# Filter stage of a two-layer backbone: modulation in slots of the last two units, tap directions summed and subtracted by the matmul, sums of squares on TensorE, stores by ScalarE

### What is the reference?

```python
def hyena_filter_spectrum(L, p):
    ...
    h = jnp.sin(fq[0] * (z @ w1 + b1))
    h = jnp.sin(fq[1] * (h @ w2 + b2))
    h = (h @ p['hy_f_w3']).reshape(L, 2, HY_ORDER, D_HY)
    h = h * jnp.exp(-t * deltas)[:, None, None, :]
    h_f, h_b = h[:, 0], h[:, 1]
    h_full = jnp.concatenate([h_f, jnp.zeros((1, HY_ORDER, D_HY), F32), h_b[1:][::-1]], axis=0)
    h_full = h_full / (jnp.sum(jnp.abs(h_full), axis=0, keepdims=True) + NORM_EPS)
    return jnp.fft.rfft(h_full, axis=0)

def trunk_layer(x, cond, p, ...):
    mod = jax.nn.silu(cond) @ p['w_ada'] + p['b_ada']
    shift, scale, gate = jnp.split(mod[:, None, :], 3, axis=-1)
    h = rms_norm(x, p['norm_g']) * (1.0 + scale) + shift
    ...
```

### Which lines change?

`w3` gets a third form: GpSimd computes the sum of the two directions' weights and their difference, so the matmul yields sum and difference of the directions; VectorE applies the decay and writes `both`, and the first column, which has no reverse direction, is written over from a small extra matmul (`first`). The absolute sum becomes ScalarE's absolute values of sum and difference and VectorE's maximum with accumulation (`magnitude`); |f| + |b| is the larger of |f + b| and |f - b|. The squares of `x` are summed over partitions by TensorE, `x` tile by tile, accumulating in PSUM, not first added on GpSimd. The 16 modulation steps (32 reductions) leave the prologue and stand in five slots of units 1 and 2 and eleven of unit 3. In the prologue the even transposes of a channel tile follow the matmuls of the next. Stores of the spectrum, the split matrices, the norms and the prompt's spectrum are issued by ScalarE. The copy of `x` to `x_state` and that of the condition move from the prologue to slot 2 of unit 0.

```diff
+    MODS = {at: i for i, at in enumerate([(1, 14), (1, 16), (2, 0), (2, 14), (2, 16)]
+                                         + [(3, s) for s in (0, 2, 3, 5, 6, 8, 9, 11, 13, 14, 16)])}
...
-        w3 = ph.sb("w3", [P, CT, 2, P])
-        w3s = ph.sb("w3s", [P, CT, 2, P], F32R)
+        w3 = ph.sb("w3", [P, 2, CT, P])
+        w3s = ph.sb("w3s", [P, 3, CT, P], F32R)
         decay = ph.sb("decay", [P, 2, NT])
-        taps = ph.sb("taps", [P, 2, 2, NT])
+        xb = ph.sb("xb", [P, 4, NT])
...
-        junk = ph.sb("junk", [P, 2, TS], mybir.dt.bfloat16)
+        once = [ph.sb(f"once{i}", [P, FOLD + 1]) for i in range(2)]
+        w3c = once[0][:, 0:BR].rearrange("p (c m) -> p c m", c=CT)
...
+        araw = ph.sb("araw", [P, D_MODEL])
+        hpo = ph.sb("hpo", [P, 3, BR])
...
+        s_ain = (S["ain0"], S["ain1"])
+        araws = (araw[:], decay[:, 0, 0:D_MODEL])
...
+        bufs = (both[:, 2, 1], xb[:, 0], xb[:, 1], xb[:, 2], xb[:, 3], spare)
+        xs = bufs + bufs[1:3]
+        condb = xb[:, 2:4].rearrange("p a n -> p (a n)")[:, 0:2 * D_MODEL].rearrange("p (a n) -> p a n", a=2)
+        waste = draw[:].rearrange("p a k n -> p (a k n)")
+        first = ps[:, 5, 16:16 + 2 * CT]
...
+        def ada_place(i):
+
+            return (0, i) if i < 4 else (i % 2 == 0, i // 2 + 2 if i % 2 else i // 2 - 2)
...
                 def load_ada(i):
-                    if i >= 3:
-                        sp.wait_ge(S["ada"], 2 * (i - 2))
-                    sp.dma_start(araw[:, i % 3], A["w_ada_first"][i]).then_inc(s_ain[i % 3], 16)
+                    if i == 4:
+                        sp.wait_ge(S["taps"], 2 * CT * NU)
+                    elif i:
+                        sp.wait_ge(S["ada"], 2 * i if i < 4 else 2 * (i - 1))
+                    b, _ = ada_place(i)
+                    sp.dma_start(araws[b], A["w_ada_first"][i]).then_inc(s_ain[b], 16)
...
                 def load_x(k):
                     if k >= 6:
-                        sp.wait_ge(S["xadd"], k - 5)
+                        sp.wait_ge(S["xmm"], k - 4)
                     sp.dma_start(xs[k], A["x"][:, k]).then_inc(s_xin[k], 16)
-                def store_spectrum(m):
-                    l, o, t = m // NS // 2, m // NS % 2, F_ORDER[m % NS]
-                    src, sem = hout[:, m % 2, :], s_st[m % 2]
-                    sp.wait_ge(S["hout"], m + 1)
-                    if t == 16:
-                        sp.dma_start(H_dram[l, o, 0, :, 2, :], src).then_inc(sem, 32)
-                    elif t % 2 == 0:
-                        sp.dma_start(H_dram[l, o, t // 2, :, 0, :], src).then_inc(sem, 32)
-                    else:
-                        sp.dma_start(H_dram[l, o, t // 2, :, 1, :], src).then_inc(sem, 32)
-
-                sp.dma_start(condb, A["cond"].to_broadcast([P, 2, D_MODEL])).then_inc(S["cond"], 16)
...
-                for k in range(6):
+                for k in range(3):
                     load_x(k)
-                load_ada(2)
                 load_w3(0)
+                for k in range(3, 6):
+                    load_x(k)
                 for u in range(2):
                     load_decay(u)
+                for k in range(6, KD):
+                    load_x(k)
                 sp.dma_start(sgn[:], A["sgn"]).then_inc(S["in"], 16)
...
+                sp.wait_ge(S["xmm"], KD)
+                sp.dma_start(condb, A["cond"].to_broadcast([P, 2, D_MODEL])).then_inc(S["cond"], 16)
+                load_ada(0)
+                for u in range(2, CT + 2):
                     load_decay(u)
-                    for i in range(9 + 2 * (u - 2), 11 + 2 * (u - 2)):
-                        load_ada(i)
-                for i in range(13, NA):
-                    load_ada(i)
-                for u in range(CT, CT + 2):
-                    load_decay(u)
-                sp.dma_start(x_state[0], A["x"]).then_inc(S["x"], 16)
...
-                        if m:
-                            store_spectrum(m - 1)
...
-                        if n == 0:
-                            keep_parts(m)
...
+                        if m == 2:
+                            sp.wait_ge(S["scond"], 1)
+                            sp.dma_start(cond_kept, condb).then_inc(S["cst"], 16)
+                            sp.dma_start(x_state[0], A["x"]).then_inc(S["x"], 16)
+                        if (n, s) == (2, 11):
+                            load_ada(4)
+                        if (n, s) in MODS:
+                            j = MODS[n, s] + (1 if MODS[n, s] < 3 else 2)
+                            if j < NA:
+                                load_ada(j)
...
+                def network(i):
...
+                def squares_sum(k):
+
+                    pe.wait_ge(S["xsq"], k + 1)
+                    for i in range(NT // P):
+                        last = pe.matmul(ps[:, 5, i:i + 1], xs[k][:, i * P:(i + 1) * P], ones[:, 0:1],
+                                         start=(k == 0 and i == 0), stop=(k == KD - 1), skip_group_check=True)
+                    last.then_inc(S["xmm"], 1)
...
+                        for c in range(CT):
+                            for i, x in enumerate(hid[n // 2]):
+                                last = pe.matmul(first[:, 2 * c:2 * c + 2], w3s[:, 1, c, :], x[:, 0:TS + 1:TS],
+                                                 start=(i == 0), stop=(i == 1))
+                        last.then_inc(S["f0"], 1)
...
                         for c in range(3):
-                            last = pe.matmul(pre[:, c, :], w3s[:, ct, d, :], x[:, c * CH:(c + 1) * CH],
+                            last = pe.matmul(pre[:, c, :], w3s[:, 2 * d, ct, :], x[:, c * CH:(c + 1) * CH],
...
+                network(0)
+                for k in range(2):
+                    squares_sum(k)
+                network(1)
+                for k in range(2, KD):
+                    squares_sum(k)
                 pe.wait_ge(S["dup"], 96)
                 for ct in range(CT):
                     for d in range(2):
                         hidden_to_taps(0, ct, d)
-                for ct in range(CT):
-                    for f in (0, 2, 4):
-                        turn(0, ct, f)
+                    if ct:
+                        for f in (0, 2, 4):
+                            turn(0, ct - 1, f)
+                for f in (0, 2, 4):
+                    turn(0, CT - 1, f)
...
-                for i in range(2):
-                    modulation(i)
...
+                    low = slice(HY_FFN, P)
+                    dve.tensor_tensor(w3s[low, 0], w3c[low], w3s[low, 0].bitcast(F32), ALU.subtract)
+                    dve.tensor_tensor(w3s[low, 1:3], w3[low], w3s[low, 1:3].bitcast(F32), ALU.subtract
                                       ).then_inc(S["w3l"], 1)
...
+                        if n:
+                            dve.wait_ge(S["fold"], 2 * folded(n - 1, ct, 3) + 2)
+                            dve.wait_ge(S["tr"], group(n - 1, ct, 4) + 1)
+                            dve.wait_ge(S["abs"], u - CT + 1)
+                        elif ct == 0:
+                            dve.wait_ge(S["lo"], 1)
+                        elif ct == 2:
+                            dve.wait_ge(S["xmm"], KD)
+                    dve.tensor_tensor(both[:, ct, d, :].rearrange("p (c n) -> p c n", c=3), pre,
                                       decay[:, u % 2, :].rearrange("p (c n) -> p c n", c=3), ALU.mult
                                       ).then_inc(S["taps"], 1)
+                    if d == 1:
+
+                        dve.wait_ge(S["taps"], 2 * u + 2)
+                        dve.wait_ge(S["f0"], n + 1)
+                        dve.tensor_copy(both[:, ct, :, 0:TS + 1:TS],
+                                        first[:, 2 * ct:2 * ct + 2].unsqueeze(1).to_broadcast([P, 2, 2])
+                                        ).then_inc(S["fix"], 1)
+
+                def magnitude(n, ct):
+
+                    u = n * CT + ct
...
+                        if 2 * u + st:
+                            dve.wait_ge(S["l1"], 2 * u + st)
+                        dve.scalar_tensor_tensor(out=a[:, cols], in0=a[:, cols], scalar=1.0, in1=b[:, cols], op0=ALU.mult,
+                                                 op1=ALU.max, accum_out=l1[:, n % 2, ct, st:st + 1]).then_inc(S["l1"], 1)
...
+                def modulation(i):
+
+                    if i == 0:
+                        dve.wait_ge(S["scond"], 1)
+                        dve.wait_ge(S["dl"], NS)
+                    b, turn = ada_place(i)
+                    dve.wait_ge(s_ain[b], 16 * turn + 16)
+                    for st in range(2):
+                        if 2 * i + st:
+                            dve.wait_ge(S["ada"], 2 * i + st)
+                        dve.tensor_tensor_reduce(waste, araws[b], condb[:, st], 1.0, 0.0, ALU.mult, ALU.add,
+                                                 modn[:, i, st:st + 1]).then_inc(S["ada"], 1)
...
-                for i in range(2, 6):
-                    modulation(i)
```

(152 more changed lines are left out.)

99 lines of the change are left out of this document (20 added, 79 removed).

### What did one profiled run look like?

How to read it: one execution, slowest core, us unless ns; L and a number is a source line. 1 busy time by engine, 2 the same in 40 slices (tenths; PEclk the granted TensorE clock), 3 DMA queues, 4 the chain that set the end, 5 groups by cost and what they waited for, 6 DMA issues and landing times. The chain is left out here.

```text
span 3625.7 us, 48034 instructions
## 1 busy us (share of the span) xinstructions
PE 3282.8 (91%) x18198; PEld 3057.4 (84%) x18198; DVE 1843.0 (51%) x2355; ACT 1082.4 (30%) x1714; POOL 791.9 (22%) x393
## 2 busy tenths in 40 slices
PE   2588899899999999988999899999999999889999
PEld 1366699889889999966899797988989999867999
DVE  7767342444544573268552332544543762288451
ACT  2244342434434112122211332444442112122221
POOL 3223121221221111122122231122121211122123
PEclk6688999999999999999999899999999999999999
DMA  6466634324422443366544523342423433466534
GB/s 207 151 206 195 213 131 130 117 89 122 129 87 91 153 159 133 127 227 212 181 161 145 179 100 116 117 125 92 122 93 117 156 138 139 146 224 203 178 134 171
DMA packets 222805, 536.29 MB, mean 148 GB/s; under 512 B 37748, under 2 KB 95861, under 8 KB 221206
## 3 DMA queue, kind: packets, MB, share of 16 engines
q1 hardware_dynamic: 215670, 507.95, 41.9%
q10 hardware_dynamic: 6912, 25.17, 2.6%
HBM read 397.80 MB, written 162.28 MB: 154 GB/s over the span
## 5 line engine op out<-in xcount | busy, mean ns | idle before, releaser
L2156 PE MATMUL ps<-hh,w_high 128*128 128x384 f32 x1152 | 409.3, 355 | 5.5 <-ACT attn_fout L2307 4.4
L2156 PE MATMUL ps<-hh,w_low 128*128 128x384 f32 x1152 | 390.0, 339 | 0.0
L2156 PE MATMUL ps<-hl,w_high 128*128 128x384 f32 x1152 | 388.4, 337 | 0.0
L1377 PE MATMUL ps<-hh,w_high 128*128 128x384 f32 x1344 | 310.5, 338 | 7.2 <-PEq L116 7.2
L1377 PE MATMUL ps<-hl,w_high 128*128 128x384 f32 x1344 | 306.2, 335 | 0.0
L1377 PE MATMUL ps<-hh,w_low 128*128 128x384 f32 x1344 | 306.0, 335 | 0.0
L2486 DVE TENSOR_TENSOR attn_wl<-ps,attn_wh 128x512 fp32r<-128x512 f32 (+2 forms) x200 | 117.4, 587 | 291.3 <-ACT attn_wh L2343 291.3
L2466 DVE TENSOR_REDUCE attn_nmax<-ps 128x1 f32<-128x1280 f32 x144 | 195.3, 1356 | 135.7 <-PE ps L2179 135.6
L1377 PEld LDWEIGHTS ps<-hh,w_high 128*128 128x128 f32 x1344 | 239.9, 188 | 11.7 <-POOLq L1476 7.8
L2333 ACT ACTIVATE low<-ps,attn_nmax 128x1280 f32<-128x1280 f32 x144 | 176.7, 1227 | 231.1 <-DVE attn_nmax L2466 231.1
L1377 PEld LDWEIGHTS ps<-hl,w_high 128*128 128x128 f32 x1344 | 240.7, 189 | 0.0
(11 more groups left out here) (301 smaller groups left out, 7284.6 us busy)
## 6 DMA issues: line engine op xcount, KB each, us to landing
tables<-in_dft_conv SPq DMA_DIRECT2D x64, 512.0 KB, 4.2
gates<-attn_fout SPq DMA_DIRECT2D x144, 192.0 KB, 3.2
branch_gate<-gates SPq DMA_DIRECT2D x48, 576.0 KB, 4.0
w_raw<-in_w_mg ACTq DMA_DIRECT2D x48, 512.0 KB, 4.0
mixin_grow<-in_w_ada SPq DMA_DIRECT2D x48, 512.0 KB, 3.6
conv_dh<-tables SPq DMA_DIRECT2D x96, 256.0 KB, 2.9
conv_dl<-tables SPq DMA_DIRECT2D x96, 256.0 KB, 3.5
aux<-qk SPq DMA_DIRECT2D x64, 288.0 KB, 6.3
```

What stands on the lines that cost most here:

```text
L1377: last = pe.matmul(dst, w[:, b, k, :], x[:, k, cols], start=(k == 0 and n == 0), stop=(k == KD - 1 and n == 2))
L2156: last = pe.matmul(ps[:, X_BANK, 0:CH], w[:, j % 2, k, :], x[:, k, (c % 3) * CH:(c % 3 + 1) * CH], start=(k == 0 and n == 0), stop=(k == K ...
```

### How fast was the old version?

| | before |
|---|---|
| median time | 3632.69 us (3 runs, 3631.86 to 3634.72) |
| the profiled execution: span | 3625.7 us |
| PE busy / DVE / ACT / POOL, share of the span | 91% / 51% / 30% / 22% |
| first prologue instruction of VectorE that needs data | 13.70 us |
| stretch 100 to 120 us: DVE busy, DMA | 19.41 of 20 us, 0.86 of the engines, 308 GB/s |
| stretch 90 to 100 us: granted TensorE clock | 0.50 |
| stretch 140 to 160, 160 to 180, 180 to 200 us: PE busy | 18.68, 10.49, 14.55 of 20 us |
| stretch 250 to 300 us: PE / DVE busy | 39.70 / 38.45 of 50 us |
| stretch 300 to 350 us: PE / DVE busy | 46.40 / 27.28 of 50 us |
| PE busy, tenths in slices 1 to 6 of 40 (90.6 us each) | 2 5 8 8 8 9 |

### Did it help?

Change in run time: +0.72%.

The changed kernel takes 3657.55 us (median of 4 runs, 3652.75 to 3663.91) against 3632.28 us before on the same chip: ratio 1.0072, 95% interval 1.0059 to 1.0085. It is 25 us slower, where 28 us less was forecast. The profiled executions last 3654.4 and 3625.7 us, 28.7 us apart.

What follows compares the result with a forecast made beforehand. It took VectorE to bound the stage's first 141 us. Prologue minus 20, unit 0 minus 3, units 1 and 2 minus 6 and modulation plus 1 gave minus 28 us: 3604 us, from 3586 to 3621 us 8 times in 10.

Steps and rivals of the forecast that it cites:

- Prologue: Before the first slot: without the modulation reductions, the first slot is ready at 120 to 125 us, not 141: minus 20 us.
- The first decay: In the prologue: VectorE's first decay starts at 60 to 65 us, hardly earlier than the 67.93 us of before.
- The eight passes of squares: In the prologue: eight passes replace one of 4.0 us; four stand ahead of the first taps, about 16 us.
- Unit 0: Stores on another queue cut TensorE's idle time, the copy of x delays matrices by up to 15 us: net minus 3 us.
- Units 1 and 2: TensorE's waits for decayed taps shrink, since GpSimd no longer works beside VectorE: minus 6 us.
- Modulation in the slots: The modulation, 2.6 us in a slot of about 4, fits mostly beside TensorE: plus 1 us.
- the way to slower: Copy of x and modulation loads in SyncE's queue starve matrices, squares delay taps: about 3642 us; slower by over 0.2%: 0.05.
- The stages behind: Everything after the filter stage, attention included: the prediction's sum holds no term for it.

### Why was the prediction wrong?

The main cause of the measured 25 us is in two parts. First, the modulation's steps, moved into the slots of the last units, cost 33.7 us there (filter stage ending at 443.7 us, at 410.0 us with them left out), more than the 18.3 us that the prologue gave. The larger part of this, 21.6 us, came back when their weights got six buffers and other slots. Second, the attention stage, which the change does not touch, takes 7.4 us more in each layer, because TensorE's code for it lies elsewhere in its program and its clock falls there: with 64 TensorE instructions of no use added to the unchanged kernel, and nothing else, it took 3648.39 us against 3628.42 us.

- **Prologue, forecast minus 20 us: right.** The first spectrum tile came 18.3 us earlier. The first decay, forecast for 60 to 65 us, came at 61.95 us, and the four channel tiles took 60.4 us from there to their last low part, against 60 computed (the later ones 15.0 us apart). The eight passes of squares took 31.5 us on TensorE, 4.0 us each; this price was read from a pass at 1.2 GHz and held at 2.4 GHz as well.
- **Unit 0, forecast minus 3 us: wrong, plus 8.2 us.** It was a gain from moving the stores to another queue, less up to 15 us for the copy of `x`. The slot of the copy grew by 15.3 us (from 3.7 to 19.0 us). With the copy issued in the prologue that slot takes 8.0 us and unit 0 89.8 us, against 89.7 us before, so the copy cost the unit 8.1 us. The stores' move did help: with them put back on SyncE unit 0 takes 104.0 us, 6.1 us more. But something else in unit 0 used that up. In the copy's slot TensorE waits 4.75 us for weights that are rounded behind the moved SiLU of the condition, a term that the forecast did not have; that it is the rest was not tested.
- **Units 1 and 2, forecast minus 6 us together: right in kind.** Unit 1 became 7.2 us shorter, and unit 2 is 67.7 us with the modulation left out, 6.8 us shorter. The forecast put all of it down to decayed taps that come sooner without GpSimd beside VectorE. TensorE's waits for them did shrink, from 5.2 us to 1.5 and 1.7 us in units 1 and 2. But the stores count too: with them put back on SyncE unit 1 took 80.8 us, 11.5 us more. The row that the forecast read, 49.2 us of such waits, belongs mostly to the prologue and unit 0; only 10.4 us of it lie in units 1 and 2.
- **Modulation in the slots, forecast plus 1 us: this is the step that failed.** (A step of the modulation is one load of weights and two reductions of VectorE on them.) The forecast read "2.6 us in a slot that lasts about 4, fits mostly beside TensorE". That compares the busy time of two engines and leaves out the load. The weights have one buffer at first and two in unit 3, so the load of step j + 2 waits in SyncE's program until VectorE has finished step j, which stands in the same slot, and the matrix parts of the next slots stand behind that wait; TensorE then idled 3.45, 3.39 and 5.33 us in unit 3 and took some 9 us more for its matmuls at a lower clock, and the unit grew from 47.8 to 70.1 us. Before, the slots of unit 3 lasted 2.8 us, not 4. With six buffers, so that no load waits for a fresh step, other slots and an early copy of `x`, the same 32 reductions let the stage end at 416.2 us; with the early copy alone it was 437.8 us. Some 12 us of the 33.7 us remain even so, and how much of them the reductions cost by themselves is open. This queue was named as the way to slower, at 3642 us in all, and slower got a chance of only 0.05; the measured time lies beyond even that.
- **The stages behind: silently taken as unchanged, plus 20.3 us.** The forecast had no term for them. In the unchanged kernel, 64 more instructions of TensorE ahead of the attention stage lowered the packets by which instructions are fetched from 164 to 110 and removed the wait of 1.48 us at the head of the loop over heads; the wait for the split queries behind it, 1.07 us before, became 2.74 us. Behind this single wait the granted clock fell (0.93 over 40 us, where it had been 1.00). Eight matmuls of no use put into the wait brought both attention stages of the changed kernel back from 547 to 540 us, and the kernel took 3641.73 us with them; in the version with six buffers the clock stayed at 1.00 there with them.

The three sums agree: -18.3 + 8.2 - 7.2 + 3.3 + 22.3 is 8.3 us for the filter stage, and 8.4 + 20.3 is the 28.7 us between the profiled executions. Of the 20.3 us, 14.8 us lie in the two attention stages; the other 5.5 us are spread over the other stages and hardly more than the 3 to 5 us by which the unchanged program differs from itself there: from the filter stage's end to the kernel's end it took 3190.4, 3193.4 and 3195.3 us in three executions, the changed program 3210.7 and 3210.0 us in two. It was not shown which boundary TensorE's code crosses: 64 instructions more changed the fetching, 317 more (the change itself) left it as with 64, and 160 beyond that turned it back.

That the wait of 1.48 us at the loop's head is a fetch is concluded, not shown: the profile names no releaser for it, and it stands in the kernels that fetch packets while the loop goes round and in no other. This reading of the fetches agrees with the Trainium skill, "Runtime: NRT & Kernel Launch", section "Instruction fetch mechanics", in that code comes in blocks by a queue of its own and that a taken branch to a block that is not held stalls; 164 packets brought 2.69 MB here. The same section says that such memory has no benefit like a cache's; here the trace decides: with the code at one place no packet was fetched from 800 to 1100 us, while the loop over heads, with some 778 matmuls in a round, went round, and with it at another 19 were.

### What carries over to other kernels?

Before work is moved into "idle" time of an engine, follow the load that feeds it: a load that reuses a buffer just released puts a wait into its queue, and everything behind it, however urgent, inherits that wait. More buffers and earlier loads, so that they wait for something long done, repaired the larger part here (21.6 of 33.7 us). Another queue gave 9.5 us, and that queue then waited for its own stores. And compare the stages a change does not touch: a few instructions more on TensorE can cost 20 us in loops far behind, and a change should be judged with that separated, as by filling the wait in both kernels.

### What did the runs show of the hardware?

- The place of a later loop in TensorE's program changes whether it is fetched again in each round: 64 TensorE instructions, whose results nobody reads, cost 20 us (3648.39 against 3628.42 us), with 110 packets of instructions in place of 164.
- Fetching less was slower. Where the loop is fetched again, TensorE waited twice, 1.48 us at the loop's head and 1.07 us behind it, and the granted clock stayed at 1.00. Where it is not, TensorE waited once, 2.76 us, and the clock fell to 1.2 GHz behind it. With such a single wait at the loop's head (2.67 us) it fell too. It is no strict rule: in one layer of one run it stayed at 1.00 behind waits of 2.88 and 2.33 us.
- Matmuls with no use can pay: eight of 512 columns per head gave 14.5 us in the changed kernel's two attention stages and cost 5 us in those of the kernel before, where the clock hardly fell.
- ScalarE as a second issuing queue was worth much when it held only stores (the filter stage ended 29.3 us earlier than with all on SyncE). With the weight loads on it as well the stage ended another 9.5 us earlier, but ScalarE then waited 31.9 of 60 us for its own stores to land.
- A matmul of one column in f32 took 351 to 353 ns at 1.2 GHz and at 2.4 GHz alike.
